# Token columns of the gated-conv (GLU) projection in three parts of 260, loads and units in a new order

### What does this kernel compute?

```python
u = x @ w_in                                   # w_in: 2048 x 5136
a, gate, q, k, v, zf = jnp.split(u, [c1, c2, c3, c4, c5], axis=-1)   # a, gate: 1024 channels each
glu = a * jax.nn.sigmoid(gate)
conv_in = jnp.concatenate([conv_hist, glu], axis=1)
ca = _causal_dwconv(conv_in, w_conv, b_conv)   # 31 taps
ca = jax.nn.silu(_layernorm(ca, g_conv_ln, b_conv_ln))
```

### What was edited?

The first two token parts of 390 columns become three of 260. The load queue and the order of the units for blocks 0 to 3 are written anew, the last part is t = 4 instead of t = 3, and convolution taps begin at unit 16 instead of 12 (two taps after each unit, of which there are now 40 instead of 32).

```diff
-GT = [(0, 390), (390, 390), (780, 292), (1072, 240)]
+GT = [(0, 260), (260, 260), (520, 260), (780, 292), (1072, 240)]
...
-    GORDER = [(m, t) for t in range(4) for m in range(4)] + [(m, t) for m in range(4, 8) for t in range(4)]
+    GORDER = [(0, 0), (0, 1), (1, 0), (1, 1), (0, 2), (1, 2), (2, 0), (2, 1), (2, 2), (0, 3), (1, 3), (2, 3),
+              (3, 0), (3, 1), (3, 2), (3, 3), (0, 4), (1, 4), (2, 4), (3, 4)] + \
+        [(m, t) for m in range(4, 8) for t in range(5)]
...
         xq(0)
-        for n in range(4):
-            piece(n)
+        piece(0)
+        piece(1)
         xq(1)
+        piece(2)
+        piece(3)
+        xq(2)
         piece(4)
         piece(5)
-        xq(2)
+        xq(3)
         piece(6)
         piece(7)
-        xq(3)
+        xq(4)
...
-            if t == 3:
+            if t == 4:
...
-            if t < 2:
-                dve.tensor_tensor(out=cin_slots(m + 1, 30, 160)[:, 3 * t:3 * t + 3, :],
-                                  in0=ps[:, :390].rearrange("p (s w) -> p s w", w=130),
-                                  in1=sg[:, :390].rearrange("p (s w) -> p s w", w=130), op=ALU.mult).then_inc(
+            if t < 3:
+                dve.tensor_tensor(out=cin_slots(m + 1, 30, 160)[:, 2 * t:2 * t + 2, :],
+                                  in0=ps[:, :260].rearrange("p (s w) -> p s w", w=130),
+                                  in1=sg[:, :260].rearrange("p (s w) -> p s w", w=130), op=ALU.mult).then_inc(
...
-            if u >= 12:
+            if u >= 16:
                 tap(2)
```

More of the change, by code:

```diff
@@ L371, in p1_pe @@
                     *tick("pe1", "ps", ("g", m, t, k)))
-            if t == 3:
-                same(("wr_used", 2 * m), ("ps", ("g", m, 3, 0)))
-                same(("wr_used", 2 * m + 1), ("ps", ("g", m, 3, 1)))
+            if t == 4:
+                same(("wr_used", 2 * m), ("ps", ("g", m, 4, 0)))
+                same(("wr_used", 2 * m + 1), ("ps", ("g", m, 4, 1)))
         for pr in range(8):
@@ L627, in p1_dve @@
             dve.wait_ge(*at("ev", ("g", m, t, 0)))
-            if t < 2:
-                dve.tensor_tensor(out=cin_slots(m + 1, 30, 160)[:, 3 * t:3 * t + 3, :],
-                                  in0=ps[:, :390].rearrange("p (s w) -> p s w", w=130),
-                                  in1=sg[:, :390].rearrange("p (s w) -> p s w", w=130), op=ALU.mult).then_inc(
+            if t < 3:
+                dve.tensor_tensor(out=cin_slots(m + 1, 30, 160)[:, 2 * t:2 * t + 2, :],
+                                  in0=ps[:, :260].rearrange("p (s w) -> p s w", w=130),
+                                  in1=sg[:, :260].rearrange("p (s w) -> p s w", w=130), op=ALU.mult).then_inc(
                     *tick("dve1", "ev", lab))
-            elif t == 2:
+            elif t == 3:
                 dve.tensor_tensor(out=cin_slots(m + 1, 30, 160)[:, 6:8, :],
```

### Where does the old version spend its time?

One profiled execution on the slowest core, in us unless ns is written; L12 is line 12 of the kernel. 1 busy time (PEld: TensorE's weight loads), 2 busy tenths in 40 slices (PEclk: granted clock), 3 DMA queues, 4 the chain that ended last, 5 costly groups with the idle time before them and its releaser, 6 DMA issues.

```text
span 3406.2 us, 52969 instructions; the slowest of 8 cores (3382.9 to 3406.2 us)
## 1 busy us (share of the span) xinstructions
PE 3223.2 (95%) x20047; PEld 1851.5 (54%) x20047; DVE 1391.0 (41%) x1959; ACT 1128.1 (33%) x2000; POOL 112.8 (3%) x200
## 2 busy tenths in 40 slices
PE   4999999999999976999999999989999999999998
PEld 2764655555555543555555545644666666654443
DVE  0595776703000002222222265257665566551116
ACT  0111111111212144888889812212333333320000
POOL 1101000000000020000000000000000000000000
PEclk8999999999999997999999999999999999999999
DMA  8655553535373597343433356934533333345545
GB/s 120 106 94 117 101 98 68 111 67 96 95 144 74 82 176 148 81 106 81 106 81 81 93 170 146 176 95 141 118 69 69 69 75 75 75 89 126 119 121 202
DMA packets 151118, 362.96 MB, mean 107 GB/s; under 512 B 30615, under 2 KB 105671, under 8 KB 133712
## 3 DMA queue, kind: packets, MB, share of 16 engines
q0 software_dynamic: 34832, 187.69, 32.0%
q1 hardware_dynamic: 116038, 171.88, 18.6%
HBM read 457.17 MB, written 87.93 MB: 160 GB/s over the span
## 4 chain that ended last, share of the span: by engine, by line
PE 85%; DMA 10%; DVE 2%; issue 2%; ACT 1%; another core or an unknown queue 0%; SPq 0%; POOL 0%; DVEq 0%; ACTq 0%; POOLq 0%
PE pp L200 53%; PE pp L1794 10%; PE pp L1016 8%; PE pp L1050 6%; PE pp L1329 6%; DMA sb_WR<-wgq 3%; DMA sb_DB<-den 2%; DMA memkT<-sb_MKF 1%; DMA den<-sb_OS 1%; DMA sb_XJ<-xk 1%; DMA mix<-sb_CO 1%; PE pp L1360 0%; DVE sb_DB L1108 0%; DVE sb_RD L1576 0%; DMA sb_Z__157<-xres 0%
## 5 line engine op out<-in xcount | busy, mean ns | idle before, releaser
L200 PE MATMUL pp<-sb_XT,sb_WS 128*128 128x357 bf16 (+1 forms) x4992 | 761.4, 315 | 1.2 <-DVE sb_XT L1370 1.2
L200 PEld LDWEIGHTS pp<-sb_XT,sb_WS 128*128 128x128 bf16 x4992 | 485.4, 97 | 274.4 <-issue 1.3
L1075 ACT ACTIVATE sb_PT<-pp 128x780 bf16<-128x780 f32 x768 | 591.0, 819 | 109.8 <-PE pp L1016 83.8
L200 PE MATMUL pp<-sb_WV,sb_XJ 128*128 128x384 bf16 (+2 forms) x3072 | 455.6, 311 | 2.3 <-ACT sb_KST L491 2.3
L200 PE MATMUL pp<-sb_XJ,sb_WK 128*128 128x512 bf16 x2048 | 448.6, 380 | 2.8 <-DMA sb_XJ<-xk 2.8
L1016 PE MATMUL pp<-sb_QH,sb_KALL 78*128 78x390 bf16 (+2 forms) x1920 | 391.2, 297 | 33.2 <-issue 6.9
L1050 PE MATMUL pp<-sb_PT,sb_VH 128*65 128x390 bf16 (+2 forms) x1920 | 387.1, 299 | 35.2 <-DVE sb_OS L1087 35.0
L200 PEld LDWEIGHTS pp<-sb_WV,sb_XJ 128*128 128x128 bf16 x3072 | 301.0, 98 | 156.6 <-issue 4.8
L200 PEld LDWEIGHTS pp<-sb_XJ,sb_WK 128*128 128x128 bf16 x2048 | 200.8, 98 | 240.2 <-issue 5.4
L598 DVE SCALAR_TENSOR_TENSOR sb_ACC<-sb_CIN,sb_wc,sb_ACC 128x1040 f32<-128x1040 f32 x232 | 301.2, 1298 | 0.0
L1016 PEld LDWEIGHTS pp<-sb_QH,sb_KALL 78*128 78x128 bf16 x1920 | 140.7, 97 | 211.7 <-issue 191.5
(11 more groups left out here) (244 smaller groups left out, 2302.9 us busy)
## 6 DMA issues: line engine op xcount, KB each, us to landing
sb_WS<-w_up POOLq DMA_DIRECT2D x22, 2048.0 KB, 12.7
sb_XJ<-xk POOLq DMA_DIRECT2D x16, 2048.0 KB, 17.8
vr<-sb_VST SPq DMA_DIRECT2D x16, 1040.0 KB, 23.1
ktr<-sb_KST SPq DMA_DIRECT2D x64, 256.0 KB, 6.5
sb_VH<-vr SPq DMA_DIRECT2D x15, 1040.0 KB, 9.8
sb_KALL<-ktr SPq DMA_DIRECT2D x15, 1030.0 KB
sb_WR<-wgq POOLq DMA_DIRECT2D x24, 512.0 KB, 29.7
sb_WM<-w_mk POOLq DMA_DIRECT2D x16, 512.0 KB, 9.7
```

The costliest lines, as they stand in the source:

```text
L200: inst = pe.matmul(out, lhsT=l, rhs=r, start=(i == 0), stop=(i == n - 1))
L1075: act.activation(out=PT[r % 4][:, :, 0:390], in_=PP[r % 2][:, :, 0:390], func=AF.Exp).then_inc(*tick("act_e", "exp", r))
```

### What were the times without the change?

| what | value |
|---|---|
| time, median of 3 runs | 3428.2 us (lowest 3425.2) |
| the profiled execution's own time | 3407.3 us |
| its span, slowest core (core 1) | 3406.2 us |
| spans of the eight cores | 3382.9 to 3406.2 us |
| TensorE (PE) busy over the span | 3223.2 us, 95% |
| VectorE (DVE) busy | 1391.0 us, 41% |
| PE, the stage's matmuls (x1408) | 208.9 us busy, 45.9 us idle before them, ended by the load of `WR` |
| DMA share in us 0 to 20, 80 to 100, 140 to 160 | 0.88, 0.00, 1.03 |

### What was predicted before the run?

The prediction took TensorE to bound the kernel, first waiting for loads. Blocks 0 to 3 ending 18.6 us earlier, less 2.3, left a gain of about 16 us: 3412 us, range 3397 to 3429.

### Faster or slower?

Change in run time: -0.42%.

| kernel | executions | median us | lowest us | ratio to the kernel before, 95% interval |
|---|---|---|---|---|
| before | 5 | 3429.45 | 3425.2 | |
| changed | 5 | 3413.38 | 3410.59 | 0.9958 [0.9938, 0.9977] |

The profiled execution of the changed kernel took 3410.6 us, that of the kernel before 3407.3 us. Two single executions are no comparison at this size; the ratio is.

The account below looks back on a forecast made before the run.

Parts of the forecast that it names:

- Two waits of 8 us, and 2 us of low clock after each, go away: TensorE in blocks 0 to 3: waits of 8.16 and 8.06 us for weight pieces, each restart costing another 2.1 us.
- The first unit starts at 24.6 us, from the sizes in the queue: Start of TensorE: the first unit needs 1552 KB in the new queue, so starts at about 24.6 us, before at 27.66.
- Part 1 lands at 33.7 us, part 2 in time for its unit: Loads of token parts: part 1 at 33.7 us after a short wait, part 2 at 45.9 for a unit at 46.5.
- Blocks 0 to 3 end at 104 us instead of 122.6: First four channel blocks: the remaining 64.5 us of work run through and end at 104 us, 18.6 us earlier.
- The wait for a later weight piece grows by 0.9 to 1.8 us: Pieces 8 and up: a narrower first unit hides less landing, so the 1.60 us wait grows by 0.9, perhaps twice.
- The queue's order has its part in it: Load queue: at 170 then 142 KB per us by the sizes, every operand after part 1 lands before its turn.
- VectorE takes two more taps a block and stays under TensorE: VectorE, busy 15.31 of 20 us: two more taps per block bring it to about 16.4 of 17.9 us.
- Later stages keep the gain: Stages after the changed one: bound by TensorE, they keep 18.6 - 2.3, about 16 us.
- The way to the other side: Changed stage: smaller loads land no earlier, more waits each cost a restart, VectorE holds PSUM banks, giving 3436 us.

Follow-up runs that it names:

- the first comparison: The changed kernel (parts of 260, new queue and unit order, later taps) against the kernel before: median 3413.38 us against 3429.45, ratio 0.9958 [0.9938, 0.9977].

### Why was the prediction right, and what it left out?

The time was forecast at 3412 us and came out at 3413.4, with a ratio of 0.9958 [0.9938, 0.9977].

The main cause of the outcome is that TensorE no longer stands for weight pieces that its old order asked for too early. With only the old order of units put back into the changed kernel, three waits of 7.7 to 11.5 us returned, the next stage (the K projection) began at 260.3 us instead of 236 to 237, and the time was 1.0075 [1.0051, 1.0099] of the kernel before. With the changed kernel and the kernel before on one chip, cores at full clock had spans of 3388.4 against 3401.5 us.

Step by step:

- *Two waits of 8 us, and 2 us of low clock after each, go away.* Right. Afterwards there were a wait of 4 to 7 us for the second token part (part 1) and one of up to 1.3 us for the third (part 2), and the clock granted from 60 to 80 us rose from 0.75 to 1.00. The restart itself is still there: the first unit, 3.55 us of work at full speed, took 5.1 to 6.4 us. The Trainium skill, "TensorE: Matmul & The Clock Gate", Part 1, says that an idle TensorE is gated to half its 2.4 GHz and gets it back only when busy again; the trace of the kernel before agrees, with a granted clock of 0.50 from 48 to 51 us and weight loads 0.32 to 0.33 us apart right after each wait, which is the 1.2 GHz level, and half of that at 2.4 GHz (16 matmuls of 390 columns in 2.65 us, 0.166 each, by the estimate of 5.3 us a unit).
- *The first unit starts at 24.6 us, from the sizes in the queue.* Mis-sized: it started at 21.5 us on average (25.9 before), so 4.4 us were won and not 3 (from 27.66 to 24.6 on the core that the forecast was made for). *Part 1 lands at 33.7 us, part 2 in time for its unit.* TensorE took part 1 up at 31.1 to 34.7 us; for part 2 it waited up to 1.3 us.
- *Blocks 0 to 3 end at 104 us instead of 122.6.* Right to a us: on the slowest core 46.46 + 60.10 less 16 matmuls (1.8) is 104.8 us. Part of this is luck: part 1 was there 1.6 us before its forecast, and a restart that cost 2.7 us instead of 2.1 and 0.9 us of wait for part 2 took it back. *The wait for a later weight piece grows by 0.9 to 1.8 us.* Right on some cores (from none to 2.62 us on core 0, from 1.50 to 3.11 on core 4), not on others (1.60 to none on core 1); on average over the eight cores the later waits grew from 1.0 to 1.4 us. The sum took 2.3 us off for them, half a us more than the upper of its own two figures and without a working for it.
- *The queue's order has its part in it.* With the old queue order under the new unit order part 1 came 5 us later, the next stage began 5 us later, and full-clock cores ended 4 us later than those of the kernel with new queue and eight convolution taps fewer on the same chip; 8 us would have followed from the sizes.
- *VectorE takes two more taps a block and stays under TensorE.* Right: 17.8 of 20 us busy, and with those eight taps left out of the units again the next stage began at 236.1 us instead of 236.5 to 237.3.
- *Later stages keep the gain.* Nearly: 15.4 us at the end of the stage, 13.1 us in the mean span on the chip where both kernels ran many times. These two come from different executions, so the missing 2 us are not shown to be lost in a certain stage. In the two profiled executions themselves only 7.6 us of the 15.4 were left in the mean span. That execution of the kernel before was a short one, 3395.0 us, where its full-clock cores took 3401.5 to 3401.9 us on three chips. The changed kernel's mean span was not steady either: 3393.7 us over the four executions of the first comparison, whose lowest pairs had mean clocks of 0.9815 to 0.9825, and 3388.4 us over the many on one chip, where the lowest pairs without a long low stretch had 0.983 to 0.9855.

Window of core 1 of the kernel before, right after its first wait of 8 us, with the granted clock of 0.50 as the third number from the end:

```profile
48.00:51.00 3.00, 2.17 (x7) 1.04 (x8) 0.00 (x0) 0.00 (x0) 0.00 (x0) 0.50 1.00 140
```

What the prediction left out is the granted clock as something that hangs on the change. Its sum has only full clock and the restarts after a wait. The metric is that of the slowest core, and in 9 of 15 executions of the kernel before on one chip, two neighbouring cores had a lower mean clock and the time was 3439 us instead of 3416. With the changed kernel this was so in 1 of 11 executions, and its median was 3404.3 us. With the same order of units and loads but parts of 390 columns it was so in 6 of 9, with a median of 3428.2 us, although its full-clock cores were just as early (3389.0 us). So the change has two effects. The order takes 12 to 15 us from every core at full clock: 12.5 us with parts of 390 on this chip, 15.2 us on another. The split into parts of 260 makes the low clock of a pair rarer, which is 24 us between the medians of the two versions there (0.9934 in all for the change); 1 of 11 against 6 of 9 is a small sample. The second cannot be seen in the trace of the kernel before, whose profiled execution had no such pair. How much of the 16 us between 3429.5 and 3413.4 us belongs to which effect is not known, as the cores' clocks of the kernel before are on record there for the profiled execution alone. The closeness of 3412 and 3413.4 is therefore in part luck.

The way to the other side, 3436 us by more waits, restarts and PSUM banks held by VectorE, did not come about in the changed kernel. Its time came with the old order of units put back under the narrow parts, 3436.3 and 3440.9 us, by more waits and restarts; whether VectorE held PSUM banks there is not shown. And with parts of 390 the new order of units alone measured slower on one chip, 1.0071 [1.0050, 1.0092], by a way not in the forecast: two of eight cores at a clock of 0.81 for 150 us, which began the next stage 26 us after the other six. On another chip, where the kernel before had such pairs in 7 of 14 executions, the same order measured 1.0001 [0.9956, 1.0045].

### What carries over to other kernels?

Where a load-bound start feeds TensorE, add up the bytes of the queue in its order and let the units follow the landing; narrow parts alone, with units that still ask for every block's weights first, cost 16 us of span here. On eight cores read spans and clocks of every core over several executions before believing a median: a change can win on each core at full clock and lose the metric on one pair. Where a pair of cores shows a low clock in a long run of wide matmuls, try the same order with narrower ones: here the low pair came in 1 of 11 executions instead of 6 of 9.

### What did the runs show of the hardware?

The low clock came as a third level: 0.81 of full speed, steady from 50 or 60 us to about 210 us, on two neighbouring cores while the other two cores of the die ran the same program at 1.00. It cost 25 to 27 us by the start of the next stage. It ended near where the last channel blocks end and the Q projection begins (an estimate: Q's 384 matmuls take 58 us of the kernel before's last 91.61 us of the stage, and the K projection began at 264 to 266 us on the low cores), while TensorE stayed 100% busy. The Trainium skill, "TensorE: Matmul & The Clock Gate", Part 1, tells of a peak-current limiter that takes a whole die to 13/16 of the clock once a third core on it runs dense matmuls, and holds it while the load lasts. The level agrees (13/16 is 0.8125), the rest does not: here all four cores of a die were dense, and in the profiled executions one pair of them was lowered or none, and only for a part of the load. By the page's rule all eight cores would run the stage as those two did, 26 us later.

A milder form showed in the changed kernel: cores 2 and 3 of its profiled execution had spells of 0.86 to 0.97 (in windows of 10 us) between 100 and 180 us, and 1008 matmuls took 133.9 us on core 2 where they took 130.05 on core 0. What in the width of the parts keeps the clock up was not isolated: with parts of 260, weight loads are also more frequent (356 against 286 in 40 us at full clock) and TensorE starts earlier.
